# Attention over pairs of heads: value products as two column tiles, row sums of p on VectorE

### What is the reference?

```python
cum = jnp.cumsum(log_f, axis=-1)
logits = einsum('bhqd,bhkd->bhqk', q, k) * scale + cum[..., :, None] - cum[..., None, :]
logits = jnp.where(s_pos[None, :] <= t_pos[:, None], logits, -jnp.inf)
p = jax.nn.softmax(logits, axis=-1)          # rows sum to one
outs.append(einsum('bhqk,bhkd->bhqd', p, v))
...
y_b = o_b * jax.nn.silu(z_b)
```

### What was edited?

A unit is now a pair of heads and a block of keys (64 units, each spread over two turns of the table, so that there are still 128 turns). Both heads' scores go into one bank, both exponentials into one tile of `p`. The value product of each head has 64 columns of V as weights and writes its own half of the partitions. V has no ones. VectorE adds up `p` over the key blocks, 128x512 an addition, 15 for each pair, and two products with a 128x64 matrix of ones per pair turn the sums into row sums. The finish runs once per pair on 128 partitions. `LAG` counts pairs of heads. Keys' high parts are kept for four heads, the combined keys for one pair, loaded block by block when the block before has been read; the maxima and the row of head 1 come before the first unit; the output weights 4 to 7 are loaded in the last pair.

```diff
-LAG = 2
-P_BUFS = 7
+LAG = 1
+P_BUFS = 4
...
-            def scores(un):
-                h, kb = UNITS[un]
-                b = st[un % ST]
+            def scores(q):
+                i, kb = UNITS[q]
+                b = st[q % ST]
                 if kb == 0:
-                    pe.wait_ge(row_ready, h + 1)
-                done(pe, p_ready, un - ST)
+                    pe.wait_ge(row_ready, 2 * i + 2)
+                if kb % PER == 0:
+                    pe.wait_ge(K1_landed[kb // PER], 16 + 32 * (i + 1))
+                done(pe, p_ready, q - ST)
...
+                for e in range(2):
+                    h, at = 2 * i + e, e * ROWS
+                    pe.matmul(b[:, at + off:at + ROWS], K1[e][:, keys], Q1[h % QBUFS][:, off:], start=True, stop=False)
+                    mm = pe.matmul(b[:, at + off:at + ROWS], K2[h % 4][:, keys], Q2[h % QBUFS][:, off:], start=False, stop=not masked)
...
-                pe.wait_ge(p_ready, un + 1)
-                pe.matmul(pv[h % 2][:, off:ROWS], v[i % 2][:, kb, e * FD:e * FD + P], p[un % P_BUFS][:, off:],
-                          start=kb == 0, stop=kb == NCH - 1).then_inc(pv_done, 1)
+                pe.wait_ge(p_ready, q + 1)
+                for e in range(2):
+                    mine = slice(e * FD, (e + 1) * FD)
+                    mm = pe.matmul(pv[i % 2][mine, off:ROWS], v[i % 2][:, kb, mine], p[q % P_BUFS][:, e, off:],
+                                   start=kb == 0, stop=kb == NCH - 1)
+                mm.then_inc(pv_done, 1)
+
+            def row_sums(i):
+                pe.wait_ge(pads_set, 1)
+                pe.wait_ge(summed_p, (NCH - 1) * (i + 1))
+                for e in range(2):
+                    mm = pe.matmul(pv[i % 2][e * FD:(e + 1) * FD, ROWS:], ones, sums[i % 2][:, e, :], start=True, stop=True)
+                mm.then_inc(den_done, 1)
...
+            def add_sums(q):
+                i, kb = UNITS[q]
+                dve.wait_ge(p_ready, q + 1)
+                if kb == 1:
+                    done(dve, den_done, i - 2)
+                    dve.tensor_tensor(sums[i % 2], p[(q - 1) % P_BUFS], p[q % P_BUFS], ALU.add).then_inc(summed_p, 1)
+                else:
+                    off = P if kb == NCH - 1 else 0
+                    dve.wait_ge(summed_p, sums_before(i, kb) - 1)
+                    dve.tensor_tensor(sums[i % 2][:, :, off:], sums[i % 2][:, :, off:], p[q % P_BUFS][:, :, off:], ALU.add).then_inc(summed_p, 1)
```

More of the change, by code:

```diff
@@ L64 @@
 LAST_FULL = [SLOT_OF["fv", 3, b] for b in range(NB)]
-END = N_SLOTS + 3
+END = N_SLOTS + 4
 QPAD = 4
@@ L156, with sums_before @@
 PLACE_K = (1, 4, 7)
-UNITS = [(h, kb) for h in range(FH) for kb in range(NCH)]
+PAIRS = FH // 2
+UNITS = [(i, kb) for i in range(PAIRS) for kb in range(NCH)]
 N_UNITS = len(UNITS)
-LAG = 2
-P_BUFS = 7
+TURNS = 2 * N_UNITS
+PAIR_TURNS = 2 * NCH
+LAG = 1
+P_BUFS = 4
 ST = 2
 AUX_BANKS = 2
-QBUFS = 3
-PAIRS = FH // 2
+QBUFS = 4
+SUM_TURN = 2 * LAG + 4
+def sums_before(i, kb):
+    return (NCH - 1) * i + max(kb, 1)
 def aux_items():
@@ L174, in put @@
         at.setdefault(u, []).append(item)
[L176 to L180, removed]
-    for i in range(1, PAIRS):
+    for i in range(1, PAIRS):
+        first = PAIR_TURNS * (i - 1)
+        for e in range(2):
+            for n in range(QCH * NB):
+                put(first + 8 + (QCH * NB * e + n) * 5 // 4, ("max", 2 * i + e, n // NB, n % NB))
+        put(first + 20, ("row", 2 * i))
+        put(first + 30, ("row", 2 * i + 1))
         for blk in range(NB):
-            put(2 * NCH * (i - 1) + NCH + 1 + blk, ("v", i, blk))
+            put(first + 17 + blk, ("v", i, blk))
     return at
@@ L189 @@
 EARLY_AT = {N_SLOTS - 2: [("max", 0, 0, i) for i in range(NB)], N_SLOTS - 1: [("max", 0, 1, i) for i in range(NB)],
-            N_SLOTS: [("v", 0, blk) for blk in range(NB)], N_SLOTS + 1: [("row", 0)]}
+            N_SLOTS: [("v", 0, 0), ("max", 1, 0, 0), ("v", 0, 1), ("max", 1, 0, 1), ("row", 0), ("max", 1, 0, 2), ("v", 0, 2), ("max", 1, 0, 3)],
+            N_SLOTS + 1: [("v", 0, 3)] + [("max", 1, 1, i) for i in range(NB)],
+            N_SLOTS + 2: [("row", 1)]}
 AUX = [x for at in (EARLY_AT, AUX_AT) for u in sorted(at) for x in at[u]]
@@ L220 @@
 CHAIN_AT = chain_items()
-END_UNIT = max(N_UNITS + LAG + 2, max(CHAIN_AT) + 4)
+END_UNIT = max(TURNS + SUM_TURN + 2, max(CHAIN_AT) + 4)
 OUT_ORDER = [4, 5, 6, 7, 0, 1, 2, 3]
@@ L248, in build @@
     gates_dram, neg_cum_dram = scratch("gates", (GATES, SEQ)), scratch("neg_cum", (FH, SEQ))
-    k_dram = {n: scratch("k_" + n, (FH // 2, P, SEQ)) for n in ("hi", "lo")}
+    k_dram = scratch("k", (FH, 2, FD, SEQ))
     q_dram = {n: scratch("q_" + n, (FH // 2, P, ROWS)) for n in ("hi", "lo")}
@@ L333, in build @@
     rounded = {"K1_": P, "K2_": FD + 2, "Q1_": P, "Q2_": FD + 2, "QM_": FD + 2}
-    A1 = carve("att_", X_HI, X_HI + 3 * X_BLOCK, [(n + str(i), SEQ) for i in range(2) for n in ("K1_", "K2_")]
-               + [("v_feat", SEQ)] + [(f"p{i}", ROWS) for i in range(P_BUFS)] + [("gate_rec1", ROWS)], rounded)
+    A1 = carve("att_", X_HI, X_HI + 3 * X_BLOCK, [(n, SEQ) for n in ("K2_0", "K2_1", "K1_0", "K1_1", "K2_2", "K2_3")], rounded)
     A2 = carve("att_", X_LO, X_LO + 3 * X_BLOCK, [(n + str(i), ROWS) for i in range(QBUFS) for n in ("Q1_", "Q2_", "QM_")]
-               + [("v0", NCH * 3 * FD), ("v1", NCH * 3 * FD)] + [(f"wo_raw{i}", D_MODEL) for i in range(WO - 1)]
-               + [(n, ROWS) for n in ("rec0", "rec1", "gate_rec0")], rounded)
-    K1, K2 = ([A1[f"{n}_{i}"] for i in range(2)] for n in ("K1", "K2"))
+               + [(f"acc{i}", 2 * ROWS) for i in range(2)] + [("v_feat", SEQ), ("v0", SEQ), ("v1", SEQ)]
+               + [(f"p{i}", 2 * ROWS) for i in range(P_BUFS)], rounded)
+    K1, K2 = [A1[f"K1_{i}"] for i in range(2)], [A1[f"K2_{i}"] for i in range(4)]
     Q1, Q2, QM = ([A2[f"{n}_{i}"] for i in range(QBUFS)] for n in ("Q1", "Q2", "QM"))
[L341 to L344, removed]
+    p = [A2[f"p{i}"].rearrange("p (e t) -> p e t", e=2) for i in range(P_BUFS)]
+    sums = [A2[f"acc{i}"].rearrange("p (e t) -> p e t", e=2) for i in range(2)]
+    v = [A2[f"v{i}"].rearrange("p (c w) -> p c w", w=P) for i in range(2)]
+    v_feat = A2["v_feat"]
+    rec = con["rec"]
     Y = place("y", RING_BASE, KT * ROWS).rearrange("p (k t) -> p k t", t=ROWS)
     za, zb = Y[:, 0:GH], Y[:, GH:]
-    wo_raw = [A2[f"wo_raw{i}"] for i in range(WO - 1)] + [place("wo_raw3", W_RAW, D_MODEL)]
+    v_at = X_LO + X_BLOCK
+    wo_raw = [place("wo_raw0", W_RAW, D_MODEL)] * WO + [place(f"wo_raw{i}", v_at + (i - WO) * D_MODEL, D_MODEL) for i in range(WO, KT)]
     y_hi = place("y_hi", X_HI + 3 * X_BLOCK, KT * ROWS, P, F32R).rearrange("p (k t) -> p k t", t=ROWS)
@@ L411, in build @@
     z_tanh = sem("z_tanh")
-    K_landed, Q_landed, rows_set = sems("K_landed", 2), sems("Q_landed", QBUFS), sem("rows_set")
+    K1_landed, head_landed, rows_set = x0_landed, sems("head_landed", QBUFS), sem("rows_set")
+    summed_p, den_done = named("summed_p den_done")
     v_landed, v_ready, aux_ready, aux_used = (
@@ L560, in load_queries, with load_keys, load_key_block @@
                 else:
-                    sp.wait_ge(scores_ready, NCH * (h - QBUFS + 1))
+                    sp.wait_ge(scores_ready, NCH * (h // 2 - 1))
                 for dst, part in ((Q1[i][0:FD], "hi"), (Q1[i][FD:], "hi"), (Q2[i][0:FD], "lo"), (QM[i][0:FD], "hi")):
[L563 to L568, removed]
-                else:
[L570 to L576, removed]
+                    sp.dma_start(dst.bitcast(F32), q_paired[part][h]).then_inc(head_landed[i], 16)
+            def load_keys(h):
+                i = h % 4
+                if h < 4:
+                    sp.wait_ge(rows_set, 1 if h < 2 else 4)
+                else:
+                    sp.wait_ge(scores_ready, NCH * (h // 2 - 1))
+                sp.dma_start(K2[i][0:FD].bitcast(F32), k_dram[h, 0]).then_inc(head_landed[i], 16)
+                sp.dma_start(K2[i][FD + 1:FD + 2].bitcast(F32), neg_cum_dram[h:h + 1]).then_inc(head_landed[i], 16)
+            def load_key_block(i, b):
+                if i > 0:
+                    sp.wait_ge(scores_ready, NCH * (i - 1) + PER * (b + 1))
+                cut = slice(b * BLOCK, (b + 1) * BLOCK)
+                for e in range(2):
+                    sp.dma_start(K1[e][:, cut].bitcast(F32), k_dram[2 * i + e, :, :, cut].rearrange("a d t -> (a d) t")).then_inc(K1_landed[b], 16)
             def load_values(i):
@@ L660, in _ @@
                     load_queries(0)
-                if s == LAST_FULL[2] + 3:
-                    load_values(0)
                     load_keys(1)
                     load_queries(1)
+                if s == LAST_FULL[1] + 3:
+                    load_values(0)
+                if s == LAST_FULL[2] + 3:
+                    for b in range(NB):
+                        load_key_block(0, b)
             for i in range(RING):
@@ L678, in _ @@
             for un in range(END_UNIT):
```

(129 more changed lines are left out.)

45 lines of the change are left out of this document (21 added, 24 removed).

### Where does the old version spend its time?

One profiled execution on the slowest core, in us unless ns is written; L12 is line 12 of the kernel. 1 busy time (PEld: TensorE's weight loads), 2 busy tenths in 40 slices (PEclk: granted clock), 3 DMA queues, 4 the chain that ended last, 5 costly groups with the idle time before them and its releaser, 6 DMA issues.

```text
span 799.5 us, 10689 instructions; the slowest of 8 cores (783.6 to 799.5 us)
## 1 busy us (share of the span) xinstructions
PE 703.2 (88%) x3842; PEld 589.9 (74%) x3842; DVE 488.9 (61%) x743; ACT 304.2 (38%) x726; POOL 131.8 (16%) x111
## 2 busy tenths in 40 slices
PE   3999799999999979699599698963999898998995
PEld 2887678888888868687487687852788687887884
DVE  5933666877867848416899899640345354544655
ACT  1014334844745747211212313212355364443440
POOL 3011010421512322230101011210001130000043
PEclk9999899999999999899799899986799899998998
DMA  8706431482682664974333133297897687876301
GB/s 260 263 0 158 140 92 53 132 203 62 149 198 53 174 132 125 183 193 153 132 119 106 54 114 109 83 256 201 255 242 201 179 198 186 269 173 134 106 1 53
DMA packets 90809, 117.79 MB, mean 147 GB/s; under 512 B 31972, under 2 KB 63972, under 8 KB 87396
## 3 DMA queue, kind: packets, MB, share of 16 engines
q1 hardware_dynamic: 90612, 116.58, 54.8%
q10 hardware_dynamic: 144, 0.52, 0.2%
HBM read 80.77 MB, written 36.31 MB: 146 GB/s over the span
## 4 chain that ended last, share of the span: by engine, by line
PE 45%; DMA 14%; DVE 14%; issue 6%; SPq 4%; ACT 3%; POOL 3%; POOLq 0%; DVEq 0%; ACTq 0%
PE bank L830 22%; PE bank L869 5%; DVE inv_tmp L1469 4%; DVE inv_X L1473 3%; DMA chain_vb<-dram_g_vb 3%; DMA dram_z<-ring 2%; PE bank L854 2%; PE bank L951 2%; PE bank L799 2%; DMA dram_k_lo<-ring 2%; DMA conv_brow<-dram_gates 2%; DVE conv_acc L1410 2%; PE bank L896 2%; PE bank L890 1%; PE bank L855 1%
## 5 line engine op out<-in xcount | busy, mean ns | idle before, releaser
L830 PE MATMUL bank<-x_hi,w_hi 128*128 128x512 f32 (+2 forms) x608 | 234.8, 386 | 29.0 <-DVE w_lo L1480 20.4
L830 PE MATMUL bank<-x_hi,w_lo 128*128 128x512 f32 (+2 forms) x608 | 227.2, 374 | 0.0
L830 PE MATMUL bank<-x_lo,w_hi 128*128 128x512 f32 (+2 forms) x608 | 227.2, 374 | 0.0
L830 PEld LDWEIGHTS bank<-x_hi,w_hi 128*128 128x128 f32 x608 | 118.2, 194 | 49.2 <-DVE w_lo L1480 21.9
L830 PEld LDWEIGHTS bank<-x_hi,w_lo 128*128 128x128 f32 x608 | 117.9, 194 | 20.0
L830 PEld LDWEIGHTS bank<-x_lo,w_hi 128*128 128x128 f32 x608 | 118.3, 195 | 17.3
L1410 DVE SCALAR_TENSOR_TENSOR conv_acc<-conv_u,constants,conv_acc 128x512 f32<-128x512 f32 (+1 forms) x108 | 90.9, 841 | 29.5 <-ACT conv_acc L1132 26.9
L988 POOL TENSOR_TENSOR w_lo<-w_raw,w_hi 128x512 fp32r<-128x512 f32 x32 | 48.8, 1547 | 204.9 <-ACT w_hi L1092 116.8
L869 PE MATMUL bank<-att_p,att_v 128*128 128x256 f32 (+1 forms) x256 | 79.4, 394 | 0.0
L1287 ACT ACTIVATE att_p<-bank,constants 128x256 f32<-128x256 f32 (+1 forms) x128 | 59.1, 467 | 52.5 <-PE bank L855 43.4
L1498 DVE TENSOR_REDUCE constants<-bank 128x1 f32<-128x512 f32 x48 | 31.6, 687 | 61.2 <-PE bank L799 60.8
(11 more groups left out here) (172 smaller groups left out, 1036.7 us busy)
## 6 DMA issues: line engine op xcount, KB each, us to landing
w_raw<-in_w SPq DMA_DIRECT2D x32, 512.0 KB, 4.3
att_K<-dram_k_hi SPq DMA_DIRECT2D x16, 512.0 KB
x_raw<-in_xT SPq DMA_DIRECT2D x7, 1024.0 KB, 7.8
dram_k_hi<-ring SPq DMA_DIRECT2D x16, 256.0 KB, 4.7
dram_k_lo<-ring SPq DMA_DIRECT2D x16, 256.0 KB, 4.8
dram_g_vb<-conv_vb SPq DMA_DIRECT2D x16, 256.0 KB, 4.2
conv_grow<-dram_gates SPq DMA_DIRECT2D x16, 256.0 KB, 4.9
conv_brow<-dram_gates SPq DMA_DIRECT2D x16, 256.0 KB, 5.6
```

The lines of the kernel that those rows point to most:

```text
L830: mm = pe.matmul(banks[bank_of(s)][:, 0:width_of(s)], w[t % 2][:, k * P:(k + 1) * P], x_cut(x, s, k), start=(k == 0 and n == 0), stop=(k = ...
```

### How long did it take before?

| what | value |
|---|---|
| time, median of 3 (range) | 809.29 us (806.5 to 830.79) |
| the profiled execution | 801.6 us, span 799.5 us on its slowest core |
| TensorE matmul busy | 703.2 us, 88% |
| VectorE busy | 488.9 us, 61% |
| ScalarE busy | 304.2 us, 38% |
| L869, value products | 256 instructions, 79.4 us |
| L854 and L855, score products | 128 instructions each, 49.6 and 37.3 us |
| L1287, exponentials | 128 instructions, 59.1 us |
| DMA, whole span | 117.79 MB, mean 147 GB/s |

### What was predicted before the run?

The prediction took TensorE to bound the attention stage as long as transfers keep up. Savings of 21 us less 3.5 for row sums and 4 for VectorE delays gave 13.5 us off 809.3: 796 us, range 775 to 814.

### What happened to the run time?

New time over old: 1.1167, so slower.

The changed kernel takes 902.11 us (median of 4 runs, 894.33 to 918.99) against 807.89 us for the kernel before: the ratio is 1.1167, with a 95% interval of 1.0923 to 1.141. It is slower by about a ninth. The profiled execution took 902.08 us, with a span of 900.1 us.

What follows compares the result with a forecast made beforehand.

Steps and rivals of the forecast that it cites:

- Around the change the kernel runs attention: Opening step: attention and delta-rule chain run interleaved, TensorE busy 19 to 20 of 20 us in most windows.
- The same bytes in a shorter stage: Transfers in the attention stage: unchanged bytes push the DMA share up, so stalls as in 720 to 740 us remain.
- The value products: Attention on TensorE: 56 us before; a pair becomes four passes into two column halves, taken to save 21 us.
- three passes in the time of four: Value products: only one head's second pass overlaps the other head's first, saving 14 us.
- full overlap: Value products: the two column halves run fully side by side, saving 28 us.
- The row sums: Attention on TensorE: the added row-sum products cost at most 4 x 0.9 = 3.5 us.
- The additions on VectorE: Attention: 60 additions of about 0.68 us, 41 us, off the path; delays to TensorE perhaps 4 us over 16 chunks.
- The attention and its transfers: Attention stage: TensorE sets its time if transfers keep up; it gets shorter, and existing stalls remain.
- The way to the other side: Attention: halves run one after another, VectorE's queue delays chain steps 22 us, about 830 us; slower by over 2%: chance 0.11.

### Why was the prediction wrong?

The main cause of the slower time is not in the attention. The change lays the keys' scratch in DRAM out by head and part, so that a projected block of 128 rows is stored to 2 heads x 64 rows in one transfer. Such a store runs on 2 of the 16 DMA engines: a share of 0.13 and 51 GB/s while only stores run, 5 us for 256 KB, 32 times. With 128 rows outermost the same stores ran at 0.98 and 192 GB/s. They pass through a ring of four buffers, on the one queue that also brings the weights. VectorE and ScalarE waited 114.3 and 82.8 us for them in place of 7.3 and 28.5, TensorE stood idle 88.9 us before the projection's products of high parts in place of 29.0, and the projection ended at 608.2 us in place of 533.9. The kernel before with this scratch alone took 885.04 us against 800.5, a ratio of 1.1029 out of the 1.1167 of the whole change. The changed kernel with each store made as two transfers of 64 rows took 826.05 us.

One more layout showed that the size of the outermost dimension decides: with stores to 4 groups x 32 rows the share was 0.26 and the rate 102 GB/s, the projection ended at 565.6 us, and the kernel before with this layout took 833.29 us. The Trainium skill, "DMA: Bandwidth & Descriptors", section "Why a DMA increments its semaphore by 16 and not by 1", states that a transfer is split over the largest number of engines, up to 16, that divides the slowest dimension of both of its patterns. By that rule 128 and 2 give two engines, and 128 and 4 give four; the traces agree, with 0.13 and 0.26.

Point by point:

- "Around the change the kernel runs attention": this is the step that failed. The change was looked for in the attention stage alone, the projection before it was taken as untouched, and the cost of storing the keys in the new layout was put at nothing without a reason. "The same bytes in a shorter stage" counted bytes and not the shape in which they are stored. The bytes are the same, 117.79 MB in both kernels, but the projection took 74.3 us more of the 100.6 us by which the span grew.
- The value products. Predicted: 21 us saved, between 14 us for three passes in the time of four and 28 us for full overlap. Measured: a pair's four passes take 0.59 us in place of 0.88, so 64 x 0.29 = 18.6 us at full clock. The 0.44 us of one value product, on which the 21 us rest, holds where a product of the delta rule follows. Units that follow one another directly took 0.67 us with their scores, 1.34 for two, against 1.17 us for a pair now, and by these the saving is an estimated 64 x 0.17 = 11 us. So the products do run partly side by side, and the term was roughly right at best and twice too large at worst. The Trainium skill, "TensorEngine Tiling (Array Packing)", section "Key Properties", says that different tiles can execute in parallel; the trace agrees in part, with 0.59 us for four passes of 0.22 us.
- The row sums. Predicted: at most 3.5 us (4 x 0.88). Measured: 0.58 us a pair (from 708.14 to the next start at 708.72 us), 2.3 us in all.
- The additions on VectorE. Predicted: 41 us of busy time, off the path, with some 4 us of delays. They took about 0.75 us each. With 48 of the 60 shrunk to one column for each head (stores repaired in both kernels) the ratio to the kernel before stayed, 1.0304 (1.0222 to 1.0386) against 1.0303 (1.022 to 1.0385). So they do not hold up TensorE by much; delays of 4 us are within these intervals and were neither shown nor excluded.
- The attention and its transfers. Predicted: a shorter stage, with stalls that remain and have no term. Measured: with each key store made as two transfers the kernel was still 3.0% slower than the kernel before, although its value products were cheaper. Its profiled execution was its fastest, 815.28 us, so the following pieces are not the whole of the 3.0%. The way from the last projection product to the delta rule's first product with its state was 48.9 us in place of 35.6. Of these 13.3 us, 8.8 lie between the first transposes of V and the first score product (13.9 us in place of 5.1, at a granted clock of 0.50 in place of 0.57): the change puts the maxima and the row of head 1 there, and the prediction gave that no term. Behind it TensorE stood idle 9.65 us for the queries of the next pair, where the kernel before stood idle 5.98 us for the delta rule's operands. From there to the output projection it took 202.2 us against 198.4, so the saving on the value products does not appear there either: TensorE's busy time fell only from 186.4 to 182.4 us, its idle time rose from 12.0 to 19.8 us, and the granted clock was 0.91 against 0.95. With the loads set apart the ratio was 1.0181 (1.0108 to 1.0255) against 1.0303 (1.022 to 1.0385), and the idle time for the queries 4.31 us. So the order of the loads is a likely part of this rest. No run moved the maxima back or changed the pacing by pairs, so the 8.8 us are located but not tested, and what makes the other 1.8% stays open.
- The way to the other side. Predicted: about 830 us, by halves that do not overlap and by VectorE's queue (the terms, 809.3 + 22 + 3.5, add up to 835). The time did end on the other side, at 902.11 us, but by neither of them.

### What carries over to other kernels?

When a change touches a buffer in DRAM, read the shape of every transfer that writes or reads it, above all the size of the outermost dimension on either side: the same bytes ran at 51, 102 and about 200 GB/s with 2, 4 and 64 or 128. A DMA share that sits at a small multiple of 1/16 while one kind of transfer runs, as 0.13 and 0.26 here, is the sign of it. And follow a buffer to the stage that fills it: here the products that the change was about got cheaper by some 11 to 18.6 us, and the stage before them lost 74.3 us.

### What did the runs show of the hardware?

A store of 256 KB on two DMA engines moved 51 GB/s, about 25.5 GB/s an engine, and on four engines 102. It also held up the queue that issued it: the chain that ended last in the changed kernel has issues of 5 us and more in a row (start us, us, what):

```profile
392.07 11.83 SPq L664
...
403.95 5.00 SPq L664
...
408.99 5.01 SPq L664
```

An issue took 5.00 us at the median, and an issue of the same store with 128 rows outermost 0.39 us for the high parts and 0.33 for the low ones. So a narrow transfer delays whatever stands behind it in the queue, and not only those who wait for it: the load of weights behind the first ten key stores was issued at 108.60 us, and at 80.52 us in the kernel before.

Two column tiles of 64 with float32 data took 0.59 us for four passes, two thirds of the 0.88 us that two value products took before a product of the delta rule, and not half. One pass beside another would give three passes of 0.22 us, 0.66 us, and full overlap 0.44 us; the measured time lies between. No run tried another order of the passes.
